# Second FFN product of the last two passes as seven half-size products, with weight sums made on chip

### Which function is being tuned?

```python
for i in range(DEPTH):                                   # 2
    h = rmsnorm(x, pre_mix_g[i])
    ...                                                  # pooling mixer, gating MLP, merge
    x = x + rmsnorm(merged @ w_o[i], post_mix_g[i])
    h = rmsnorm(x, pre_ffn_g[i])
    f = jnp.square(jax.nn.relu(h @ w_ff1[i])) @ w_ff2[i] # 1024 -> 4096 -> 1024
    x = x + rmsnorm(f, post_ffn_g[i])
    gate = jax.nn.sigmoid(x @ w_ple_gate[i])
    e = p[i] @ w_ple_proj[i]
    x = x + rmsnorm(gate * e, post_ple_g[i])
```

### What does the change do?

In passes 2 and 3 the product with w_ff2 is no longer computed for each stream by itself. The two streams (512 tokens each), the two halves of the hidden features (2048 each) and the even and odd chunks of the output make a 2 x 2 by 2 x 2 block product, which is computed with seven block products M1 to M7 (Strassen's scheme). Each is 4 output chunks of 16 matmuls of 128x512. VectorE makes five sums or differences of hidden features in place (t4, t3, t1, t7, t6, four pieces of 128x2048 bf16 each), and ScalarE and VectorE put the products together in SBUF (16 copies on ScalarE, 32 adds on VectorE a pass). The gain of the norm moves from the copy out of PSUM to the final add. The block order of these passes has 14 blocks of weights in the place of 8.

Five of the seven products need sums of weights. They are made on chip for both layers: 16 pieces of w_ff2 (128 rows of 16 KB) are loaded beside the weight stream by GpSimd's queue, VectorE makes five 128x1024 bf16 sums of each, and SyncE's queue stores them to HBM; 5, 5, 3 and 3 pieces in passes 0 to 3. Their room is that of three small constant tables. The scratch for software DMA descriptors is set to 8192 bytes.

```diff
 FF1, FF2, GATE0, PROJ, GATE1 = 17, 25, 33, 34, 35
+M2, M4, M5, M1, M7, M3, M6 = range(7)
+SLOT0 = NBLK
+SEVEN = 2
+PARTS_PER = (5, 5, 3, 3)
+PARTS_AT = ({PA1: 0, O1: 1, FF1: 2, FF1 + 6: 3, FF2 + 1: 4}, {PA1: 0, O1: 1, FF1: 2, FF1 + 6: 3, FF1 + 7: 4},
+            {PA1: 0, O1: 1, FF1: 2}, {PA1: 0, O1: 1, FF1: 2})
...
+def piece(p, n):
+
+    g = sum(PARTS_PER[:p]) + n
+    return divmod(g, 8)
...
+def block_order(p):
+
+    if p < SEVEN:
+        return list(range(NBLK))
+    return [j for j in range(FF2) if p < L or j != POOLW] + [SLOT0 + n for n in range(14)] + list(range(GATE0, NBLK))
+
+
+STREAM = [(p, j) for p in range(NPASS) for j in block_order(p)]
 BLOCK_AT = {pj: i for i, pj in enumerate(STREAM)}
...
+    nc = bass.Bass("TRN2", target_bir_lowering=False, dynamic_dma_scratch_size=8192)
...
+        PARTS = sb("PARTS", [128, BLK], BF16)
...
+            def seven(p, i, rows4=range(4)):
+
+                for r in rows4:
+                    if i in (M2, M4, M5):
+                        ends = {M2: (aW(p, 2 * r + 1),), M4: (dW(p, r),), M5: (dW(p, 4 + r),)}[i]
+                    else:
+                        ends = (dW(p, {M1: 9 + 2 * r, M7: 16 + r, M3: 21 + 2 * r, M6: 28 + r}[i]),)
+                    b = block(p, SLOT0 + 2 * i + r // 2)
+                    bk = banks(1, *ends)[0]
+                    tile["W", A, p, 4 * i + r] = [bk]
+                    s, c0 = {M2: (A, 0), M4: (A, 16), M5: (B, 16), M3: (B, 0), M1: (A, 0), M7: (A, 16), M6: (B, 16)}[i]
+                    for k in range(16):
+                        if i == M2:
+                            q.wait_ge(*dF[A](p, k))
+                        elif i == M5:
+                            q.wait_ge(*dF[B](p, 16 + k))
+                        else:
+                            q.wait_ge(*{M4: dT4, M3: dT3, M1: dT1, M7: dT7, M6: dT6}[i](p, k // 4))
+                        at = (r % 2) * 2048 + k * 128
+                        m = e.matmul(PS[:, bk, :], WB[:, b, at:at + 128],
+                                     S[s].u(2 + (c0 + k) // 8, (c0 + k) % 8, OWN0, COLS), start=(k == 0), stop=(k == 15))
+                    m.then_inc(mW.hit(p, 4 * i + r), 1)
...
@@ -628,13 +694,21 @@
                 ff1(A, 3, [2, 3])
                 for s, j in ((A, 4), (A, 5), (B, 3), (B, 4), (B, 5), (A, 6), (A, 7), (B, 6), (B, 7)):
                     ff1(s, j)
-                for s, j in ((A, 0), (A, 1), (B, 0), (B, 1), (A, 2), (A, 3), (A, 4), (B, 2), (B, 3), (B, 4),
...
-                ff2(B, 6)
-                ff2(B, 7)
-                ple(A, p, lambda: sums(B, p, FFO))
+                if p < SEVEN:
+                    for s, j in ((A, 0), (A, 1), (B, 0), (B, 1), (A, 2), (A, 3), (A, 4), (B, 2), (B, 3), (B, 4),
+                                 (A, 5), (A, 6), (A, 7), (B, 5)):
+                        ff2(s, j)
+                    sums(A, p, FFO)
+                    ff2(B, 6)
+                    ff2(B, 7)
+                else:
+                    for i in (M2, M4, M5, M1, M7):
+                        seven(p, i)
+                    seven(p, M3, [0])
+                    sums(A, p, FFO)
+                    seven(p, M3, [1, 2, 3])
+                    seven(p, M6)
+                ple(A, p, lambda: sums(B, p, FFO), 1 if p < SEVEN else 3)
...
+            def part_copy(p, i, r):
+
+                q.wait_ge(*mW(p, 4 * i + r))
+                src = ps(("W", A, p, 4 * i + r), [(0, TT)])
+                if i == M2:
+                    e.activation(out=S[A].f(FFO_O, 2 * r + 1, OWN0, COLS), in_=src, func=AF.Copy).then_inc(aW.hit(p, 2 * r), 1)
+                    e.activation(out=S[B].f(FFO_O, 2 * r + 1, OWN0, COLS), in_=src, func=AF.Copy, scale=-1.0).then_inc(
+                        aW.hit(p, 2 * r + 1), 1)
+                else:
+                    s, n = ((A, 8) if i == M4 else (B, 12))
+                    e.activation(out=S[s].f(FFO_O, 2 * r, OWN0, COLS), in_=src, func=AF.Copy).then_inc(aW.hit(p, n + r), 1)
 
...
+            def hidden(s, c0):
+                return S[s].U[2 + c0 // 8].rearrange("p (c t) -> p c t", c=8)[:, c0 % 8:c0 % 8 + 4, OWN0 - S[s].off[2]:COLS - S[s].off[2]]
+
+            def t4(p, n):
+                q.wait_ge(*dF[A](p, 16 + 4 * n + 3))
+                t = hidden(A, 16 + 4 * n)
+                e.tensor_tensor(out=t, in0=t, in1=hidden(A, 4 * n), op=ALU.subtract).then_inc(dT4.hit(p, n), 1)
+
+            def t3(p, n):
+                q.wait_ge(*dF[B](p, 16 + 4 * n + 3))
+                t = hidden(B, 4 * n)
+                e.tensor_tensor(out=t, in0=t, in1=hidden(B, 16 + 4 * n), op=ALU.subtract).then_inc(dT3.hit(p, n), 1)
+
+            def t1(p, n):
+                q.wait_ge(*mW(p, 4 * M2 + 3))
+                q.wait_ge(*dT4(p, n))
+                t = hidden(A, 4 * n)
+                e.tensor_tensor(out=t, in0=t, in1=hidden(B, 16 + 4 * n), op=ALU.add).then_inc(dT1.hit(p, n), 1)
+
+            def t7(p, n):
+                q.wait_ge(*mW(p, 4 * M4 + 3))
+                q.wait_ge(*dT1(p, n))
+                t = hidden(A, 16 + 4 * n)
+                e.tensor_tensor(out=t, in0=t, in1=hidden(A, 4 * n), op=ALU.add).then_inc(dT7.hit(p, n), 1)
+
+            def t6(p, n):
+                q.wait_ge(*mW(p, 4 * M5 + 3))
+                q.wait_ge(*dT3(p, n))
+                q.wait_ge(*dT1(p, n))
+                e.tensor_tensor(out=hidden(B, 16 + 4 * n), in0=hidden(B, 4 * n), in1=hidden(A, 4 * n), op=ALU.add).then_inc(
+                    dT6.hit(p, n), 1)
+
+            def part_add(p, i, r):
+
+                q.wait_ge(*mW(p, 4 * i + r))
+                src = ps(("W", A, p, 4 * i + r), [(0, TT)])
+                a0, a1 = (S[A].f(FFO_O, 2 * r + h, OWN0, COLS) for h in range(2))
+                b0, b1 = (S[B].f(FFO_O, 2 * r + h, OWN0, COLS) for h in range(2))
+                if i == M4:
+                    q.wait_ge(*aW(p, 8 + r))
+                    e.tensor_tensor(out=a1, in0=a1, in1=src, op=ALU.add).then_inc(dW.hit(p, r), 1)
+                elif i == M5:
+                    q.wait_ge(*aW(p, 12 + r))
+                    e.tensor_tensor(out=a0, in0=a0, in1=src, op=ALU.subtract).then_inc(dW.hit(p, 4 + r), 1)
+                elif i == M1:
+                    q.wait_ge(*dW(p, 4 + r))
+                    e.tensor_tensor(out=a0, in0=a0, in1=src, op=ALU.add).then_inc(dW.hit(p, 8 + 2 * r), 1)
+                    q.wait_ge(*aW(p, 2 * r + 1))
+                    e.tensor_tensor(out=b1, in0=b1, in1=src, op=ALU.add).then_inc(dW.hit(p, 9 + 2 * r), 1)
+                elif i == M7:
+                    q.wait_ge(*dW(p, 8 + 2 * r))
+                    e.tensor_tensor(out=a0, in0=a0, in1=src, op=ALU.add).then_inc(dW.hit(p, 16 + r), 1)
+                elif i == M3:
+                    q.wait_ge(*aW(p, 12 + r))
+                    e.tensor_tensor(out=b0, in0=b0, in1=src, op=ALU.add).then_inc(dW.hit(p, 20 + 2 * r), 1)
+                    q.wait_ge(*dW(p, 9 + 2 * r))
+                    e.tensor_tensor(out=b1, in0=b1, in1=src, op=ALU.add).then_inc(dW.hit(p, 21 + 2 * r), 1)
+                else:
+                    q.wait_ge(*dW(p, 21 + 2 * r))
+                    e.tensor_tensor(out=b1, in0=b1, in1=src, op=ALU.add).then_inc(dW.hit(p, 28 + r), 1)
+
+            def weight_sums(p, *every):
+
+                for n in every:
+                    if n >= PARTS_PER[p]:
+                        continue
+                    if (p, n) != (0, 0):
+                        l, before = piece(p, n - 1)
+                        q.wait_ge(s_sum[l], 16 * (before + 1))
+                    q.wait_ge(*s_part(p, n))
+                    a11, a12, a21, a22 = (PARTS[:, i * 1024:(i + 1) * 1024] for i in range(4))
+                    e.tensor_tensor(out=OB[:, SUMS_OF[M2], :], in0=a21, in1=a22, op=ALU.add)
+                    e.tensor_tensor(out=OB[:, SUMS_OF[M5], :], in0=a11, in1=a12, op=ALU.add)
+                    e.tensor_tensor(out=OB[:, SUMS_OF[M1], :], in0=a11, in1=a22, op=ALU.add)
+                    e.tensor_tensor(out=OB[:, SUMS_OF[M7], :], in0=a12, in1=a22, op=ALU.subtract)
+                    e.tensor_tensor(out=OB[:, SUMS_OF[M6], :], in0=a21, in1=a11, op=ALU.subtract).then_inc(dSum.hit(p, n), 1)
...
                 pool(B, p, 7)
-                pa(A, p, *range(8))
+                pa(A, p, *range(4))
+                weight_sums(p, 0)
+                pa(A, p, *range(4, 8))
                 pa(B, p, *range(8))
                 pb(A, p, 0, 1, 2, 3)
                 pb(B, p, 0, 1, 2, 3)
+                weight_sums(p, 1)
...
                 relu_sq(A, p, 13)
                 ffn_eps(B, p, 1)
+                weight_sums(p, 2)
                 relu_sq(A, p, *range(14, 24))
-                relu_sq(B, p, *range(12, 24))
-                relu_sq(A, p, *range(24, 32))
+                relu_sq(B, p, 12, 13, 14)
+                if p:
+                    weight_sums(p, 3)
+                relu_sq(B, p, *range(15, 23))
+                if not p:
+                    weight_sums(p, 3)
+                relu_sq(B, p, 23)
```

(209 more changed lines are left out.)

15 lines of the change are left out of this document (3 added, 12 removed).

### What did one profiled run look like?

How to read it: one execution, slowest core, us unless ns; L and a number is a source line. 1 busy time by engine, 2 the same in 40 slices (tenths; PEclk the granted TensorE clock), 3 DMA queues, 4 the chain that set the end, 5 groups by cost and what they waited for, 6 DMA issues and landing times.

```text
span 2072.9 us, 30646 instructions; the slowest of 8 cores (2068.0 to 2072.9 us)
## 1 busy us (share of the span) xinstructions
PE 2018.4 (97%) x10744; PEld 1027.7 (50%) x10744; DVE 1125.1 (54%) x1801; ACT 836.4 (40%) x1338; POOL 81.7 (4%) x155
## 2 busy tenths in 40 slices
PE   6999999999999999999999999999999999999996
PEld 4566656666555444444444444444444444444442
DVE  2667484213865848421576666741177575753137
ACT  4462163212756316321474614531166540742125
POOL 0000000000000000000000000000000000000000
PEclk9999999999999999999999999999999999999998
DMA  9446335444433634645485443434344434345332
GB/s 194 77 66 128 62 62 93 82 77 77 92 62 62 132 62 69 100 72 94 93 215 142 102 74 70 84 69 82 61 102 74 72 82 79 62 74 100 63 70 82
DMA packets 37380, 182.09 MB, mean 88 GB/s; under 512 B 3440, under 2 KB 6640, under 8 KB 19440
## 3 DMA queue, kind: packets, MB, share of 16 engines
q0 software_dynamic: 22768, 147.87, 41.0%
q1 hardware_dynamic: 13920, 31.17, 4.7%
q10 hardware_dynamic: 544, 1.08, 0.2%
HBM read 311.19 MB, written 12.58 MB: 156 GB/s over the span
## 4 chain that ended last, share of the span: by engine, by line
PE 88%; DVE 4%; issue 3%; ACT 3%; DMA 2%; DVEq 0%; ACTq 0%; POOLq 0%; SPq 0%
PE PS L366 69%; PE PS L383 10%; PE PS L450 5%; PE PS L403 1%; DMA WB<-wst 1%; PE PS L491 1%; DVE XA L1274 1%; PE PS L459 1%; ACT U1B L680 1%; ACT U1A L680 1%; PE PS L477 1%; DMA XA<-xT 0%; PE PS L409 0%; DVE XB L1266 0%; DVE U1B L1241 0%
## 5 line engine op out<-in xcount | busy, mean ns | idle before, releaser
L366 PE MATMUL PS<-U0A,WB 128*128 128x512 bf16 (+2 forms) x2304 | 402.0, 334 | 2.3 <-ACT U56A L749 1.7
L366 PE MATMUL PS<-U0B,WB 128*128 128x512 bf16 x1792 | 395.6, 379 | 0.0
L366 PEld LDWEIGHTS PS<-U0A,WB 128*128 128x128 bf16 x2304 | 223.6, 98 | 166.4 <-issue 3.4
L366 PEld LDWEIGHTS PS<-U0B,WB 128*128 128x128 bf16 x1792 | 173.8, 98 | 203.7
L794 ACT ACTIVATE TMP<-PS 128x512 f32<-128x512 f32 (+1 forms) x256 | 150.6, 598 | 238.6 <-PE PS L366 213.2
L680 ACT ACTIVATE U1A<-PS 128x512 f32<-128x512 f32 (+1 forms) x64 | 37.2, 599 | 423.4 <-PE PS L383 216.8
L1533 POOL DMA_DIRECT2D WB<-wst x137 | 72.5, 530 | 1847.9 <-PE PS L366 1272.6
L366 PE MATMUL PS<-U3A,WB 128*128 128x512 bf16 (+1 forms) x640 | 118.2, 338 | 0.0
L366 PE MATMUL PS<-U3B,WB 128*128 128x512 bf16 x512 | 117.7, 379 | 0.0
L1241 DVE TENSOR_TENSOR U1A<-U1A 128x512 bf16<-128x512 f32 (+3 forms) x64 | 44.3, 691 | 98.1 <-ACT U1A L680 98.1
L366 PE MATMUL PS<-U2A,WB 128*128 128x512 bf16 (+1 forms) x480 | 91.6, 338 | 0.0
(11 more groups left out here) (206 smaller groups left out, 2776.8 us busy)
## 6 DMA issues: line engine op xcount, KB each, us to landing
WB<-wst POOLq DMA_DIRECT2D x131, 1024.0 KB, 9.2
WB<-wst POOLq DMA_DIRECT2D x8, 512.0 KB, 5.6
wfold<-WB SPq DMA_DIRECT2D x4, 1024.0 KB, 5.0
outT<-XA SPq DMA_DIRECT2D x16, 256.0 KB, 4.5
outT<-XB SPq DMA_DIRECT2D x16, 256.0 KB, 5.6
WB<-wfold POOLq DMA_DIRECT2D x4, 1024.0 KB, 5.0
XB<-xT SPq DMA_DIRECT2D x4, 512.0 KB, 6.9
U2A<-wsT SPq DMA_DIRECT2D x4, 512.0 KB, 6.3
```

Of the source, the lines that this page charges most:

```text
L366: m = e.matmul(PS[:, bk, 0:w], WB[:, b, k * kstride + fi * 128: k * kstride + (fi + 1) * 128], rhs(k, c0, c0 + w), start=(k == 0), stop=(k ...
```

### How long did it take before?

| | |
|---|---|
| time, median of 3 runs | 2076.16 us (2075.58 to 2115.12) |
| span of the profiled execution, slowest core | 2072.9 us (cores: 2068.0 to 2072.9) |
| granted TensorE clock, mean of each core | 0.996 to 0.997 |
| PE busy | 2018.4 us, 97% of the span |
| DVE busy | 1125.1 us, 54% |
| ACT busy | 836.4 us, 40% |
| weight queue (software), share of 16 DMA engines' span | 41.0% |
| chain that ended last, by engine | PE 88%, DVE 4%, issue 3%, ACT 3%, DMA 2% |

### What did the forecast say?

TensorE was taken to bound the kernel where the change acts. Removed matmuls save 27.5 us, about 3 us are given back, so 2052 us, 1.2% less, was predicted, from 2045 to 2066.

### What happened to the run time?

The edit hardly moved the run time (-0.46%).

| | before | after |
|---|---|---|
| time, median | 2076.16 us | 2065.79 us (2064.82 to 2066.08, 5 runs) |
| ratio, 95% interval | | 0.9954 (0.994 to 0.9969) |
| span, slowest core | 2072.9 us | 2063.5 us |
| PE busy, matmuls | 2018.4 us, 10744 | 1995.7 us, 10616 |
| DVE busy | 1125.1 us | 1246.1 us |

The kernel became 10.4 us faster by the table, where 24 us were forecast. 128 matmuls are gone, as the change says. The rows of before are of core 0, those of after of core 1, the slowest of each run; where it matters, the text gives all cores.

The account below looks back on a forecast made before the run.

Parts of the forecast that it names:

- The matmuls saved: Second FFN product, last two passes: 64 of 512 matmuls removed in each, 13.8 us a pass, 27.5 us in all.
- VectorE has room in the product: Second FFN product: 32 adds (22 us), twenty hidden-feature sums (34 us) and earlier work keep VectorE busy at most some 80 of about 97 us.
- The weight stream keeps up: Seven-part products: a block needed every 6.9 us; loads land in 9.2 us (converting) or 5.0 (bf16), four buffers give over 14.
- The give-back of 3 us: Expected waits and late loads together return about 3 us of the 27.5 us saved.
- Waits of 1 us or so: Second FFN product, where the squares of A are summed: each sum has one product (14 us) of time.
- a late load: Where a piece of weight sums stands ahead of merging adds feeding the output product, it may cost 1 to 2 us.
- The pieces of weight sums: At most 4.2 us of VectorE each, about 65 us over 16; the first FFN product leaves 50 us free a pass.
- a pause of that length: First FFN product: eight PSUM banks hide VectorE's pause for a piece of weight sums, at most 4.2 us.
- its strongest rival: VectorE stands for a late piece or store in sixteen places, TensorE lacks banks: 4 us each, 64 us, time 2113 us.

### Why was the prediction wrong?

The forecast was 2052 us (2045 to 2066), 24 us faster; the kernel took 2065.79 us, some 10 us faster. That this is still at the upper end of the range is luck: no term of the forecast's sum stands for what happened. The main cause is one wait: VectorE reaches the fifth piece of weight sums of pass 1 while the store of the fourth still reads the only buffer of sums. That store took 33.3 us from issue to landing, VectorE stood 17.5 us, and TensorE ran out of PSUM banks and stood 9.1 us and then ran at half clock; 9.7 to 13.1 us were lost by core. With a buffer of its own for that one piece the kernel took 2052.48 us, where the kernel before took 2074.75 beside it: within 1 us of the forecast.

- **The matmuls saved: right.** 64 matmuls a pass were put at 13.8 us; the product went from 110.9 to 97.1 us in pass 2, with TensorE busy throughout.
- **VectorE has room in the product: right.** At most 80 of 97 us were forecast, 60 of 98 were measured. A sum of hidden features of 128x2048 took 1.22 us, where four times the 512-column add (1.7) had been the bound.
- **The weight stream keeps up: right.** Blocks of sums landed in 6.2 us, converting ones in 10.1, and TensorE waited for no block in the seven-part products.
- **The give-back of 3 us: too small even without the store.** The embedding stage behind the product became 2.5 us longer in each of the two passes, 5 us in all (43.1 us in place of 40.6), by waits of TensorE. Waits of 1 us or so had been expected inside the product, and 1 to 2 us for a late load. Before, ScalarE squared the last chunk of B straight out of PSUM; now VectorE adds it to a sum in SBUF first, so the sum of B's squares, placed eight matmuls later, was ready later, and the gates of A and the copies of B's x, which come behind it, were late. That chain is read from the trace; no run took it apart.
- **The pieces of weight sums: this step failed.** The forecast priced a piece by VectorE's work (at most 4.2 us; measured 5 x 0.68 = 3.4) and by a late load (1 to 2 us), and took the eight banks to hide a pause of that length. They did hide that: with the wait for the store removed, a wait of 2.55 us for the load and the adds in the same place cost nothing. What the sum put at nothing is that a piece cannot start until the store of the one before has landed; how long a store takes beside the weight stream was not worked out at all. The forecast named the case as its strongest rival, at 4 us in each of sixteen places; it came in one place, and there it cost some 12 us.

Why the store was slow: it wrote 640 packets of 2 KB while the weight queue had four 1 MB transfers under way (three blocks and the fifth piece), in packets of 8 KB. From 876 to 900 us the trace has 421 of the store's packets and 377 of the weight queue's: the queues take turns, and a queue of small packets gets a small share of the bytes. An estimate from these counts: with 16 DMA engines a turn takes 16 x 24 / 421 = 0.91 us, and the 40 packets that each engine has to store come to some 36 us, against 33.3 measured. Stored in rows of 10 KB, with the one buffer and the wait kept, no store took over 16.2 us, and the kernel took 2052.58 us. All bytes were the same, so a limit by bytes is ruled out.

The Trainium skill, "DMA: Bandwidth & Descriptors", section "Queues, rings and completion order", says that each DMA engine takes turns between the queue rows that have work, a packet at a time, a packet being typically some 9 to 17 descriptors. The trace agrees with that rule on the turns (421 to 377 in 24 us). On their size it does not, though its records do not name the engine and show this only indirectly. Nearly equal numbers would come of longer turns too, but turns of nine rows or more would start the store's rows in bursts, and pairs of rows that start within half a microsecond are no more frequent than an even spread gives (0.99 of it, mean of the eight cores over 18 us of that store).

The two runs that took the halves apart add up: the sums alone, with nobody using them, cost 14.1 us (2088.80 against 2074.75), and the change without the wait gains 22.3 us (2052.48 against 2074.75); -8.2 us is close to the -9.8 measured (-10.9 against -10.8 by the mean span of the eight cores).

### What carries over to other kernels?

When an engine that empties TensorE's PSUM banks reuses a buffer that a DMA still reads, price the landing of that DMA beside all that the other queues move at that time, not its median: here the median store took 11.2 us and the one that mattered 33.3. Give stores that share the DMA engines with a busy stream of large rows long rows too, or a second buffer; either brought back about 12 us. And where a product's result is put together in steps, look at the stage behind it for what its last step delays.

### What did the runs show of the hardware?

- Two DMA queues with work shared the engines by packets and not by bytes: 421 packets of 2 KB to 377 of 8 KB, and 126 of 10 KB to 136 of 8 KB. One 1.25 MB store in rows of 2 KB took 33.3 us from issue to landing beside the weight queue, and another of the same shape 6.8 us with that queue idle.
- A pause of 9.1 us cost TensorE more than its length: the granted clock was 0.50 from 904 to 912 us, in the pause and for the first microseconds after it, and 48 matmuls took 13.22 us in place of 10.5.
